# Reordering the helper engines' work in the seven-product feed-forward stages

**Profile.** One profiled execution on the slowest core, in us unless ns is written; L12 is line 12 of the kernel. 1 busy time (PEld: TensorE's weight loads), 2 busy tenths in 40 slices (PEclk: granted clock), 3 DMA queues, 4 the chain that ended last, 5 costly groups with the idle time before them and its releaser, 6 DMA issues. The chain is left out here.

```text
span 3557.2 us, 45538 instructions
## 1 busy us (share of the span) xinstructions
PE 3457.5 (97%) x17188; PEld 2817.4 (79%) x17212; DVE 1858.0 (52%) x2779; ACT 1428.2 (40%) x2212; POOL 418.3 (12%) x338
## 2 busy tenths in 40 slices
PE   9999999999999999999999999999999999999998
PEld 7787789967778996888876688877888886688885
DVE  3386867766686775333376733335333267733325
ACT  4243534445553444332344533225332334533324
POOL 0000000010200002221001022102221001022102
PEclk9999999999999999999999999999999999999999
DMA  4200233322123322333220233313333220133322
GB/s 147 89 1 30 83 95 101 98 85 73 36 78 96 106 94 75 100 94 106 84 73 16 71 99 95 111 61 101 94 95 107 82 85 19 54 101 94 112 71 77
DMA packets 80377, 292.64 MB, mean 82 GB/s; under 512 B 8912, under 2 KB 11728, under 8 KB 79952
## 3 DMA queue, kind: packets, MB, share of 16 engines
q1 hardware_dynamic: 79632, 289.31, 25.6%
q10 hardware_dynamic: 576, 1.05, 0.1%
HBM read 288.22 MB, written 2.10 MB: 82 GB/s over the span
## 5 line engine op out<-in xcount | busy, mean ns | idle before, releaser
L158 DVE TENSOR_TENSOR w_low<-w_raw,w_high 128x1024 fp32r<-128x1024 f32 (+3 forms) x395 | 500.7, 1268 | 1222.6 <-ACT w_high L153 1222.5
L192 PE MATMUL bank<-x_high,w_high 128*128 128x512 f32 x2216 | 870.9, 393 | 19.9 <-DVE w_low L158 7.2
L193 PE MATMUL bank<-x_low,w_high 128*128 128x512 f32 x2216 | 863.0, 389 | 0.0
L194 PE MATMUL bank<-x_high,w_low 128*128 128x512 f32 x2216 | 862.9, 389 | 0.0
L153 ACT CAST w_high<-w_raw 128x1024 fp32r<-128x1024 f32 (+3 forms) x395 | 421.5, 1067 | 758.0 <-PE bank L194 750.2
L192 PEld LDWEIGHTS bank<-x_high,w_high 128*128 128x128 f32 x2216 | 416.5, 188 | 121.9 <-DVE w_low L158 11.6
L194 PEld LDWEIGHTS bank<-x_high,w_low 128*128 128x128 f32 x2216 | 416.2, 188 | 87.2
L193 PEld LDWEIGHTS bank<-x_low,w_high 128*128 128x128 f32 x2216 | 416.4, 188 | 86.4 <-issue 1.7
L192 PE MATMUL bank<-hidden_high,w_high 128*128 128x512 f32 x1056 | 411.7, 390 | 10.5 <-DVE w_low L1096 10.5
L193 PE MATMUL bank<-hidden_low,w_high 128*128 128x512 f32 x1056 | 411.0, 389 | 0.0
L194 PE MATMUL bank<-hidden_high,w_low 128*128 128x512 f32 x1056 | 410.8, 389 | 0.0
(11 more groups left out here) (609 smaller groups left out, 5169.0 us busy)
## 6 DMA issues: line engine op xcount, KB each, us to landing
w_raw<-in_stream SPq DMA_DIRECT2D x413, 512.0 KB, 3.5
w_raw<-in_stream SPq DMA_DIRECT2D x64, 704.0 KB, 4.0
w_raw<-in_stream SPq DMA_DIRECT2D x32, 384.0 KB, 3.1
w_raw<-in_stream SPq DMA_DIRECT2D x4, 576.0 KB, 3.6
dft_positions<-in_dft SPq DMA_DIRECT2D x2, 1024.0 KB, 4.8
w_raw<-in_stream SPq DMA_DIRECT2D x16, 128.0 KB, 2.1
out<-result SPq DMA_DIRECT2D x4, 512.0 KB, 2.7
h<-in_x ACTq DMA_DIRECT2D x4, 256.0 KB, 6.7
```

The lines of the kernel that those rows point to most:

```text
L158: self.nc.vector.tensor_tensor(self.lo[:, j % 2, 0:size], self.raw[:, j % RAW_SLOTS, 0:size], self.hi[:, j % 2, 0:size].bitcast(F32), ALU. ...
L192: nc.tensor.matmul(out, lhs[0], rhs[0], start=start, stop=False)
L193: nc.tensor.matmul(out, lhs[0], rhs[1], start=False, stop=False)
L194: return nc.tensor.matmul(out, lhs[1], rhs[0], start=False, stop=stop)
```

**Old kernel.**

- time, median of 3 runs: 3561.35 us (3558.96 to 3563.44)
- profiled execution: 3558.96 us
- its span: 3557.2 us
- TensorE (PE) busy: 3457.5 us, 97%
- VectorE (DVE) busy: 1858.0 us, 52%
- ScalarE (ACT) busy: 1428.2 us, 40%
- GpSimd (POOL) busy: 418.3 us, 12%
- TensorE clock granted: 0.997 of full

**Reference program.**

```python
def swiglu(x, w13, w2):
    a, b = jnp.split(x @ w13, 2, axis=-1)
    return (jax.nn.silu(a) * b) @ w2

def first_block(...):
    for layer in range(DEPTH):                 # DEPTH = 2
        ...                                    # mixers
        x = layer_norm(ALPHA * x + mix, ln_g[layer, 0], ln_b[layer, 0])
        x = layer_norm(ALPHA * x + swiglu(x, ffn_w13[layer], ffn_w2[layer]), ln_g[layer, 1], ln_b[layer, 1])
    return x
```

**Change tried.** It moves work within the lists of ScalarE and VectorE in the pairs; nothing is added or removed, and TensorE's and the DMA queue's lists stay.

```diff
@@ act_pairs
         for n in range(a, b + 1):
             up = n % 2
+            if n > a:
+                self.act_copy(act, S, 3, n - 1)
             self.act_copy(act, S, 1, n)
             if n == 0 and opening:
                 opening()
-            if up and n - 2 >= a:
-                self.act_hidden(act, S, f, n - 2, 0)
             if n < b:
                 self.act_part(act, S, "A11", n + 1)
             else:
@@
             if n < b:
                 self.act_part(act, S, "A12", n + 1)
+            if not up:
+                self.act_silu(act, S, "11", n)
             self.act_part(act, S, "A22", n)
             if n > a:
+                if up:
+                    self.act_silu(act, S, "21", n - 1)
+                else:
+                    self.act_hidden(act, S, f, n - 1, 1)
                 self.act_copy(act, S, 2, n)
             if n < b:
                 self.act_part(act, S, "S2", n + 1)
             else:
                 self.act_high(act, S, c + 1, self.down_at[f] + 1)
-            if n > a:
-                if up:
-                    self.act_silu(act, S, "21", n - 1)
-                else:
-                    self.act_hidden(act, S, f, n - 1, 1)
-            if not up:
-                self.act_silu(act, S, "11", n)
             self.act_part(act, S, "S4", n)
             if n > a and up:
                 self.act_silu(act, S, "12", n - 1)
             if n < b:
                 self.act_part(act, S, "S1", n + 1)
-                self.act_copy(act, S, 3, n)
+            if n > a and not up:
+                self.act_hidden(act, S, f, n - 1, 0)
+            if n < b:
                 self.act_part(act, S, "S3", n + 1)
         self.act_copy(act, S, 3, b)
@@ dve_pairs
                 self.dve_sum(dve, S, "S1", n + 1)
                 self.dve_sum(dve, S, "S2", n + 1)
             if n > a:
-                self.dve_part(dve, S, "S3", n)
                 self.dve_join(dve, S, "22", n - 1)
-            if up and n - 2 >= a:
-                self.dve_hidden(dve, S, f, self.group(n - 2), 0)
             if n < b:
                 self.dve_part(dve, S, "A11", n + 1)
-            else:
-                self.dve_low(dve, S, c, self.down_at[f])
-            if n > a:
-                if up:
-                    self.dve_scale(dve, S, "22", n - 1)
-                else:
-                    self.dve_multiply(dve, S, "22", n - 1)
+            if n > a and up:
+                self.dve_scale(dve, S, "22", n - 1)
             if n < b:
                 self.dve_part(dve, S, "A12", n + 1)
+            if n > a and not up:
+                self.dve_multiply(dve, S, "22", n - 1)
             self.dve_join(dve, S, "11", n)
-            self.dve_part(dve, S, "A22", n)
+            if n == b:
+                self.dve_low(dve, S, c, self.down_at[f])
             if not up:
                 self.dve_scale(dve, S, "11", n)
+            self.dve_part(dve, S, "A22", n)
             if n > a:
                 if up:
                     self.dve_scale(dve, S, "21", n - 1)
@@
             else:
                 self.dve_low(dve, S, c + 1, self.down_at[f] + 1)
-            if n > a and not up:
-                self.dve_hidden(dve, S, f, self.group(n - 1), 1)
             self.dve_part(dve, S, "S4", n)
             if n > a:
                 self.dve_join(dve, S, "12", n - 1)
             if n < b:
                 self.dve_sum(dve, S, "S4", n + 1)
-            if n > a:
-                if up:
-                    self.dve_scale(dve, S, "12", n - 1)
-                else:
-                    self.dve_multiply(dve, S, "12", n - 1)
+            if n > a and up:
+                self.dve_scale(dve, S, "12", n - 1)
             if n < b:
                 self.dve_part(dve, S, "S1", n + 1)
+            if n > a and not up:
+                self.dve_multiply(dve, S, "12", n - 1)
+                self.dve_hidden(dve, S, f, self.group(n - 1), 1)
+            if n < b:
+                self.dve_part(dve, S, "S3", n + 1)
+            if n > a and not up:
+                self.dve_hidden(dve, S, f, self.group(n - 1), 0)
         self.dve_join(dve, S, "22", b)
```

**After the run.** Slower: a run takes 0.8% more time than it did.

The change made the kernel slower: 3588.74 us (median of 4 runs, 3585.49 to 3591.58) against 3560.15 us, a ratio of 1.008 (95% interval 1.0061 to 1.0097), or 28.6 us. The execution that was profiled took 3594.86 us, with a span of 3593.1 us.

What follows compares the result with a forecast made beforehand. The prediction took TensorE to bound the pairs, with 7.6 us of waits to win; 3561 less 2.5 us gave 3559 us, 8 times in 10 between 3552 and 3567.

Steps and rivals of the forecast that it cites:

- TensorE sets the time in the pairs; VectorE is nearly full but keeps up: Paired products of both feed-forward stages: in a steady 20.10 us, TensorE is busy throughout, VectorE for 19.38 us.
- A reordering that leaves TensorE's list alone can only win what TensorE waits for: In the pairs: the gain is at most 7.6 us, 5.5 us waiting on joins and 2.1 us on low parts.
- S3's low part ahead of the sums fills VectorE's DMA wait at the second set of a phase and wins 2.5 us: Each phase's second pair: the join for quarter 22 starts 0.60 us earlier; six times, at most 3.6 us, counted as 2.5.
- The waits ahead of A11 in the second set stay, and the end of a phase has slack: Second pair: two low-part waits stay; phase end: first low down weights come about 2 us later, several us before use.
- At worst, ScalarE's hidden cast ahead of S3's cast makes join 22 late, 14 times 0.69 us, for 3569 us: 14 even pairs behind a phase's first: late joins stall TensorE, adding about 10 us; chance of slower 0.14.

**Why the prediction was wrong.**

**The main cause.** The change put work on ScalarE that waits for VectorE ahead of casts that VectorE itself waits for: SiLU of quarter 11 (SiLU 11) ahead of the cast of A22, and two casts of hidden rows ahead of the casts of S2 and S3. In each even set behind the first of a phase the two engines then handed the turn to each other three times, and VectorE idled 0.99, 0.88 and 0.61 us. VectorE was busy 37.94 of 40.32 us in four sets, so it could not make that up: its waits for ScalarE grew from 1.6 to 6.5 us in four sets, and the four sets grew from 40.32 to 44.07 us. Over both stages TensorE's waits ahead of products grew from 7.5 to 27.3 us; with what each restart costs beside its wait, TensorE lost 36.9 us ahead of products instead of 9.6, and the kernel went from 3560.15 to 3588.74 us. The largest single piece is SiLU 11 ahead of the cast of A22: put back behind it, with all the rest of the change kept, the kernel took 3566.8 us, 22 us less.

That VectorE sets the pace shows in the lengths of the four sets. Less VectorE's waits in them they come to nearly the same: 44.07 less 6.5, 37.6 us, in the changed kernel; 43.70 less 6.0, 37.7 us, with ScalarE's two moved copies of bank Y (2 and 3) put back; 41.75 less 4.5, 37.2 us, with SiLU 11 put back. TensorE needs 40.32 us for them. By an estimate from these figures VectorE can wait 2.6 to 3.1 us in four sets before they grow, and it waited 1.6 us of that in the kernel before.

**TensorE sets the time in the pairs; VectorE is nearly full but keeps up.** Right for the kernel before, and it held the warning. VectorE's share of 94% (37.94 of 40.32 us) was read as "keeps up" when it also says that about 1 us of idleness in two sets is all that it can take. By the page, VectorE was busy 52% of the span; that average hides the stage that matters. The Trainium skill (Perfetto Trace Analysis, "Optimization Strategy") says that the most-contended engine can change between regimes, and that the gaps on it are to be looked for within the regime of interest. This trace shows a milder case: in the pairs of the kernel before TensorE was still the busiest engine (40.32 of 40.32 us), but VectorE's share was 94% there against 52% over the span.

**A reordering that leaves TensorE's list alone can only win what TensorE waits for.** As a bound on the gain, 7.6 us, this was sound. As a sum it is the step that failed: it left no term for what the reordering can lose. VectorE's list was followed up to join 22; on ScalarE only the hidden cast ahead of S3's cast was priced, and nothing asked what stands behind SiLU 11 now. The trace of the kernel before had the answer, in the timelines of ScalarE and VectorE in the third set:

```profile
434.69 0.62 ACT L1000 CAST part_high<-w_raw 128x512 fp32r<-128x512 f32 x1 [0.82 <-PE bank L908]
```

```profile
436.45 0.41 DVE L1137 TENSOR_TENSOR hidden_and_gated<-sq_sum_and_last,bank 128x256 f32<-128x256 f32 x1
436.78 0.68 DVE L1102 TENSOR_TENSOR part_low<-w_raw,part_high 128x512 fp32r<-128x512 f32 x1
```

ScalarE cast A22 at 434.69 us; join 11, which SiLU 11 waits for, started at 436.45, and VectorE took up the cast directly behind it, at 436.78. With SiLU 11 ahead, that cast can't start before the join has ended, so it had to be late for VectorE. The term that was missing, for all three hand-overs together, measured 19.8 us of waits and about 7.5 us of restarts behind them.

**S3's low part ahead of the sums fills VectorE's DMA wait at the second set of a phase and wins 2.5 us.** Right in mechanism and in size, but only seen when the harm was taken out. With VectorE's whole new list, and ScalarE's list the old one but for the hidden cast of row 0, TensorE's waits fell from 7.5 to 5.0 us, and the kernel took 3559.05 us against 3562.4 us (0.9989, interval 0.998 to 0.9999). In the changed kernel itself TensorE's waits for joins at the second set of a phase were 6.1 us instead of 5.5: the DMA wait was filled, but VectorE had idled 0.99 us for A22's cast shortly before.

**The waits ahead of A11 in the second set stay, and the end of a phase has slack.** Right: 2.1 us before and after, and TensorE's waits for the low part of the down weights were 11.4 us both times.

**At worst, ScalarE's hidden cast ahead of S3's cast makes join 22 late, 14 times 0.69 us, for 3569 us.** It named one of the three hand-overs, the smallest (0.61 us), and counted it alone; the kernel took 20 us more than this worst case. Nor did TensorE wait for join 22 in those 14 sets of the changed kernel: its waits for joins stayed six, as before. The other two hand-overs were left out, and waits on a nearly full engine don't count singly: SiLU 11 ahead of A22's cast, alone in the kernel before, cost 8.5 us, where the slack took up much of it; within the change the same exchange was worth 22 us.

**How the cause could not be read.** TensorE's waits named ScalarE's copies 2 and 3 (19.2 us in 29 starts), and these had been moved. Putting both copies back still left 3582.83 us: the waits went to the joins of VectorE instead. VectorE's own waits told more: 6.0 us in four sets there and 6.5 in the changed kernel.

**Not tried.** With SiLU 11 put back, 4.0 us are left (3566.8 against 3562.8 us, with TensorE's waits of 0.45 us on average ahead of A22 in 12 even sets). In that kernel VectorE still waits 0.88 and 0.60 us ahead of the low parts of S2 and S3 in each even set, as in the changed kernel, so the two hidden casts ahead of those casts fit what is left. With VectorE's new list and both hidden casts behind the casts of S2 and S3, VectorE had no wait above 0.4 us in four sets. But the two casts were not put back one by one, so the share of each is not shown. The lower clock of some executions of the changed kernel (0.993 to 0.995) was not followed up either; at the same clock the difference stood.

**What to carry to other kernels.**

When the lists of two helper engines are reordered, follow each engine's list for operations that wait for the other helper, and look at what now stands behind them: it inherits the wait. Take the busy share of the helpers from the stage, not from the span; at the 94% seen here a wait of 1 us in every second set was no longer free (8.5 us over the kernel), and several such waits add up once the slack is used. If a wait of the main engine moves to another operation when its releaser is brought forward, stop chasing releasers and look at the waits of the engine behind them.

**What the runs showed that was not expected.**

Taking away 9 to 10 us of TensorE's waits had no effect on their sum, twice: 27.4 us with copy 2 put back, and 27.1 us with copy 3 put back, against 27.3 us. And a short wait cost TensorE about 0.26 us beside its own length: the overlap of neighbouring matmuls is lost (0.28 us long, 0.12 us apart), and the first one behind the wait took 0.38 to 0.39 us. The profile counts this as busy time, so 29 more waits cost about 7.5 us beside the 19.8 us that the waits show.
